# Mixer A's softmax normalisation: a two-source VectorE multiplication with a broadcast reciprocal in place of the scalar one

**Profile.** One profiled execution on the slowest core, in us unless ns is written; L12 is line 12 of the kernel. 1 busy time (PEld: TensorE's weight loads), 2 busy tenths in 40 slices (PEclk: granted clock), 3 DMA queues, 4 the chain that ended last, 5 costly groups with the idle time before them and its releaser, 6 DMA issues.

```text
span 1191.0 us, 21905 instructions; the slowest of 8 cores (1182.9 to 1191.0 us)
## 1 busy us (share of the span) xinstructions
PE 1106.2 (93%) x8652; PEld 1023.8 (86%) x8652; DVE 570.9 (48%) x1251; ACT 443.9 (37%) x957; POOL 490.1 (41%) x549
## 2 busy tenths in 40 slices
PE   6899999999999999999999988888889978989996
PEld 5898998998989989989898778888889956889995
DVE  4436354355263543453633447878872247334412
ACT  5334344344343443443433434333343336321101
POOL 3737344355273443553631036655663242021101
PEclk9999999999999999999999898999999989789998
DMA  9445343535563434443325183444445532268881
GB/s 275 132 95 132 92 141 100 111 95 121 120 149 92 126 117 111 93 99 78 83 53 151 49 293 101 140 146 142 133 140 173 161 97 91 82 192 284 281 260 19
DMA packets 67120, 159.32 MB, mean 134 GB/s; under 512 B 31958, under 2 KB 34215, under 8 KB 66027
## 3 DMA queue, kind: packets, MB, share of 16 engines
q1 hardware_dynamic: 67019, 157.92, 46.6%
HBM read 153.82 MB, written 26.23 MB: 151 GB/s over the span
## 4 chain that ended last, share of the span: by engine, by line
PE 70%; DVE 16%; issue 4%; POOL 3%; ACT 3%; DMA 2%; SPq 0%; ACTq 0%; DVEq 0%; POOLq 0%
PE bank L117 14%; PE bank L427 14%; PE bank L119 13%; PE bank L118 13%; DVE arena L1293 4%; PE bank L898 4%; PE bank L929 3%; DVE arena L813 2%; POOL arena L1201 2%; PE bank L942 2%; DVE arena L1292 1%; DMA arena<-sin 1%; ACT w_hi L395 1%; PE bank L907 1%; DVE arena L801 1%
## 5 line engine op out<-in xcount | busy, mean ns | idle before, releaser
L117 PE MATMUL bank<-hi_arena,w_hi 128*128 128x266 f32 (+4 forms) x1552 | 501.4, 323 | 43.4 <-DVE w_lo L403 11.8
L118 PE MATMUL bank<-lo_arena,w_hi 128*128 128x266 f32 (+4 forms) x1552 | 484.8, 312 | 0.0
L119 PE MATMUL bank<-hi_arena,w_lo 128*128 128x266 f32 (+4 forms) x1552 | 484.6, 312 | 0.0
L117 PEld LDWEIGHTS bank<-hi_arena,w_hi 128*128 128x128 f32 x1552 | 295.8, 191 | 63.6 <-issue 44.2
L118 PEld LDWEIGHTS bank<-lo_arena,w_hi 128*128 128x128 f32 x1552 | 296.5, 191 | 0.6
L119 PEld LDWEIGHTS bank<-hi_arena,w_lo 128*128 128x128 f32 x1552 | 295.7, 191 | 0.1
L403 POOL TENSOR_TENSOR w_lo<-w_raw,w_hi 128x1024 fp32r<-128x1024 f32 (+1 forms) x85 | 209.1, 2464 | 172.4 <-ACT w_hi L395 172.4
L801 DVE CUSTOM_DVE_ANT_0 arena<-bank,arena 66x392 f32<-66x392 f32 (+1 forms) x128 | 70.7, 587 | 159.3 <-PE bank L898 159.2
L732 POOL TENSOR_TENSOR arena<-arena 128x272 f32<-128x272 f32 (+3 forms) x72 | 65.3, 907 | 135.0 <-ACT arena L647 98.2
L427 PE MATMUL bank<-arena 128*128 128x134 f32 (+1 forms) x808 | 105.3, 291 | 9.3 <-ACT arena L1162 8.5
L395 ACT CAST w_hi<-w_raw 128x1024 fp32r<-128x1024 f32 (+1 forms) x100 | 103.9, 1039 | 25.9 <-PE bank L119 13.9
(11 more groups left out here) (181 smaller groups left out, 1335.9 us busy)
## 6 DMA issues: line engine op xcount, KB each, us to landing
w_raw<-weights SPq DMA_DIRECT2D x122, 512.0 KB, 4.8
arena<-weights SPq DMA_DIRECT2D x96, 512.0 KB, 4.6
roll<-cache SPq DMA_DIRECT2D x32, 511.8 KB, 6.6
roll<-cache SPq DMA_DIRECT2D x8, 511.0 KB, 7.0
arena<-weights SPq DMA_DIRECT2D x10, 384.0 KB, 3.9
w_raw<-weights SPq DMA_DIRECT2D x6, 384.0 KB, 4.0
arena<-x SPq DMA_DIRECT2D x4, 400.0 KB, 7.2
arena<-x SPq DMA_DIRECT2D x2, 768.0 KB, 14.4
```

Source lines behind the costliest of these rows:

```text
L117: pe.matmul(out, w_hi, x_hi, start=first, stop=False)
L118: pe.matmul(out, w_hi, x_lo, start=False, stop=False)
L119: return pe.matmul(out, w_lo, x_hi, start=False, stop=last)
```

**Old kernel.**

| | before |
|---|---|
| median time of 3 runs | 1213.37 us |
| lowest and highest | 1190.68 and 1219.69 us |
| span of the profiled execution (slowest core) | 1191.0 us (cores: 1182.9 to 1191.0) |
| PE (TensorE) busy | 1106.2 us, 93% |
| DVE (VectorE) busy | 570.9 us, 48% |
| POOL (GpSimd) busy | 490.1 us, 41% |
| ACT (ScalarE) busy | 443.9 us, 37% |
| changed line, L813 | 64 operations, 80.7 us, mean 1261 ns |

**Task.**

```python
def masked_softmax_lse(s, mask):
    s = jnp.where(mask, s, NEG_INF)
    m = s.max(axis=-1, keepdims=True)
    e = jnp.exp(s - m)
    den = e.sum(axis=-1, keepdims=True)
    return e / den, (m + jnp.log(den))[..., 0]

def dilated_band_attention(q, k, v, win, dil):
...
    s = jnp.einsum('nbqhd,nbphd->nhbqp', qb, kk).astype(jnp.float32) * SCALE
...
    probs, lse = masked_softmax_lse(s, mask)
    o = jnp.einsum('nhbqp,nbphd->nbqhd', probs, vv)
...

def mixer_a_prompt(x, pos, w_qkv, w_o):
    q, k, v = a_project(x, pos, w_qkv)
...
    for g, (win, dil) in enumerate(DILATED_GROUPS):
        o, lse = dilated_band_attention(q[:, :, g], k[:, :, g], v[:, :, g], win, dil)
...
    y = merge_by_denominator(outs, lses).astype(x.dtype).reshape(B, S, N_HEADS_A * HEAD_DIM) @ w_o
```

**Patch.** VectorE's multiplication by a scalar operand (one value in each partition) becomes a multiplication of two tensors, the second of which is the same value read again for each of the 842 columns (a step of zero). The reciprocal, the order of the work and the waits are as before.

```diff
--- before.py
+++ after.py
@@ -810,7 +810,7 @@
                 dve.wait_ge(s_exp, 2 * s + h + 1)
                 dve.reciprocal(m.rden[:, h:h + 1], m.den[:, h:h + 1]).then_inc(s_rden, 1)
                 dve.wait_ge(s_rden, 2 * s + h + 1)
-                dve.tensor_scalar(m.sp[:, h], m.sp[:, h], m.rden[:, h:h + 1], None, ALU.mult).then_inc(s_norm, 1)
+                dve.tensor_tensor(m.sp[:, h], m.sp[:, h], m.rden[:, h:h + 1].broadcast_to((W0, SCORES)), ALU.mult).then_inc(s_norm, 1)
 
         def spread_sample_probs():
```

**After the run.** The kernel now needs 0.94% more time.

The changed kernel is slower: the ratio of its time to the kernel before is 1.0094, with a 95% interval of 1.0072 to 1.0115. On the 1190 us of the kernel before that is 11 us. The medians of four runs each are 1211.74 us (1200.84 to 1225.09) and 1202.87 us (1190.68 to 1219.69), the latter with a fourth run of the kernel before at 1192.37 us; both hold some disturbed executions, in which one die is slower whatever the kernel, and the ratio leaves those out.

What follows compares the result with a forecast made beforehand. TensorE was taken to bound the kernel where the change acts; 0.8 to 0.9 us a pair, times seven, added 6 us to the profile's 1191, giving 1197 us. With the measured spread, the forecast was 1205 us, range 1192 to 1228.

Steps and rivals of the forecast that it cites:

- Where the change acts: In mixer A, only the seven multiplications TensorE waited for (12.4 us in all) cost time; the other 57 stay hidden.
- the sum: 0.8 to 0.9 us a pair at the exposed multiplications, times seven, 6 us; the profiled 1191 us would become 1197 us.
- The operation's own length: 842 columns in two-source form take about 1030 ns, 0.38 to 0.44 us more; VectorE's busy time grows by 26 us.
- No escape from GpSimd: The two-source multiplication still waits for GpSimd's subtraction; if it ran beside it, the kernel would get 11 us faster.
- The longer wait, 6 us: First exposed multiplication ends 0.4 us later, delaying GpSimd's subtraction equally; the second needs 0.4 us more; seven pairs, 6 us.
- The time that was named: Whole kernel 1205 us, range 1192 to 1228; chances 0.02 faster by over 2%, 0.92 within 2%, 0.06 slower.

**Why the prediction had the place right and the size wrong.**

**Main cause.** Of the 64 multiplications, TensorE waits for 7: the second head of the third class of query tokens, in seven of eight head pairs. The slower form lengthens that wait, and the longer wait also makes TensorE's clock fall to its lower level more often. Both halves are measured. With the clock held, a pair takes 79.90 us instead of 79.03, seven times 0.87, 6.1 us: 4.2 us are the longer wait for the second head (16.6 instead of 12.4 us), most of the rest is the first head, whose multiplication now ends too late as well. Slow stretches (matmuls at the lower granted clock) stand behind 43 of 56 such waits instead of 18 and take 9.0 us per core instead of 3.5, another 5.5 us. Together 11.6 us; the measured ratio of 1.0094 is 11 us of 1190.

**Where the change acts: right.** The forecast was that only the multiplication that TensorE waits for costs time and that the other 57 stay hidden. With the third class alone back in the scalar form the ratio was 1.0005, though VectorE was busy 25 us longer than before; with the third class alone in the two-source form it was 1.0091. The prediction called this place the second class, though. It is the third (t = 2): it is normalised in slot 5, when GpSimd has just been given the weight subtraction of that slot. The place was read rightly and named wrongly, which changes no term of the sum.

**The operation's own length: right.** About 1030 ns for 842 columns were expected from VectorE's rate in other two-source operations; 1031 ns were measured against 653 in the scalar form. The extra busy time of the 64 multiplications, forecast at 26 us, was 26.1 us; VectorE as a whole gained 33 us; most of the rest is a rotary multiplication of queries and keys, which took 4.8 us longer in all. Outside the exposed place none of it showed in the kernel's time.

**No escape from GpSimd: right.** The expectation that both forms wait for GpSimd's running operation held: the exposed second multiplication went from 2.57 to 3.00 us instead of falling to 1.03. When GpSimd was held back at this place, the same multiplication took 1.03 us and the kernel was 0.9907 of the time before. More of the exposed wait is thus GpSimd's subtraction than the multiplication. The Trainium skill says the same in "SBUF — State Buffer", section "Who interferes with whom": an operation of VectorE with two inputs in SBUF contends with a GpSimd operation that reads SBUF, and one in a two-port mode, which `tensor_scalar` can enter, contends with GpSimd altogether; whichever comes second is blocked until the first is done. The trace agrees for both forms (2.57 and 3.00 us against 653 and 1031 ns unhindered).

**The longer wait, 6 us: right as far as it went.** 0.8 to 0.9 us a pair were forecast and 0.87 measured. The trace shows it as twice 0.43 to 0.44 us: the first multiplication takes 1.53 us instead of 1.09 and pushes GpSimd's subtraction back, and the second takes 3.00 us instead of 2.57.

**The step that failed: the sum ended there.** It took every matmul after the wait to run as before. The trace of the kernel before already held the warning: behind 18 of its 56 waits of 1.8 us the matmuls ran at the lower granted clock and the next class came 1.53 us later. This term was put at nothing without a reason; it is nearly as large as the one counted (5.5 beside 6.1 us). That the longer wait brings it, and not the form of the multiplication, was shown with all multiplications in the scalar form: three small reciprocals behind the exposed one, which TensorE had to wait for too, raised its wait to 2.7 us, and 44 of 56 places had a slow stretch, ratio 1.0094. With GpSimd held back and waits of 0.4 us none of 56 had one, though all 64 multiplications had the two-source form. "TensorE: Matmul & The Clock Gate" in the Trainium skill, section "What's actually happening", says why an idle engine is followed by slow matmuls: the clock is gated by how busy the array has been, with the slow level as the default that activity releases. The traces agree in kind, with the granted clock at 1.00 before the wait and 0.61 in the 2 us after it, in the changed kernel.

**The time that was named: wrong.** The sum said 6 us slower, but the time given, 1205 us with a range of 1192 to 1228, lay below the median of 1213.37 us that stood for the kernel before. 1191 us of the profile plus 6 were mixed with measured times that spread by 29 us, and the result was a number that reads as a gain. A forecast of a ratio (1.005) would have kept its direction; on that median it would have been 1219 us. The measured median of 1211.74 us lies inside the range, which says little: the range is far wider than the effect of 11 us, and the direction that 1205 us implied was the wrong one.

**What to carry to other kernels.**

Find the few instances of an operation that the bounding engine waits for, and price only those: here 16 of 64 multiplications carried the whole loss, and 48 were free. Then price what the wait does to the engine that waits: a wait of TensorE costs its length and often a stretch of slow matmuls behind it (here behind a third of the waits of 1.8 us and three quarters of those of 2.4 us), so count how often the present waits are followed by one. If VectorE's operation there waits for GpSimd, look at the order of GpSimd's work too; here it was the stronger lever: holding one subtraction back by 2.1 us at the exposed place gained 0.9% even with the slower form.

**What the runs showed of the hardware that was not expected.**

TensorE's clock fell behind short waits, and not every time: behind 0 of 56 waits of 0.4 us, 18 and 19 of 56 of 1.8 us (two kernels), 43 and 46 of 56 of 2.4 us (two kernels) and 44 of 56 of 2.7 us, each counted in one profiled execution. So from 2.4 to 2.7 us no further rise is seen. Each fall cost about 1.53 us, with a few of 2.7 to 3.1 us. What decides between two equal waits was not tried.

VectorE and GpSimd took turns: a multiplication that had been issued during a GpSimd subtraction ran when that one ended and before GpSimd's next, which waited in its turn. In the kernel before, the first subtraction ended at 275.99 us (2.72 us from 273.27 us), the multiplication issued at 273.87 us ended 0.45 us later, at 276.44 us, and the second subtraction, issued at 275.94 us, took 2.75 us instead of the usual 2.39. With the two-source form the multiplication ended 0.90 us after the first subtraction (278.78 and 277.88 us), and the second subtraction took 3.15 us.
